# Two layers of a hybrid encoder on one core: a new order of the attention units, recurrence halves on alternating banks, identities scaled on GpSimd

**Trace summary.** The page is one execution under the profiler, slowest core; times in us unless marked ns, Lnnn a source line. Parts: engine busy times, 40 slices in busy tenths (PEclk is TensorE's granted clock), DMA queues, the critical chain, the costliest instruction groups (busy, mean ns, idle before and its releaser), DMA issues.

```text
span 2668.1 us, 47880 instructions
## 1 busy us (share of the span) xinstructions
PE 2520.3 (94%) x19186; PEld 2430.2 (91%) x19186; DVE 1257.1 (47%) x1645; ACT 775.0 (29%) x1107; POOL 263.8 (10%) x151
## 2 busy tenths in 40 slices
PE   5999999997789999999999999999967999999996
PEld 5999999986569999999999999999945799999996
DVE  6434335764544434335654343467445354343456
ACT  3212223523343212223232221234244332122232
POOL 3000004000004000003400000040000120000043
PEclk9999999997899999999999999999969999999998
DMA  3322223211002222222223222221100022222222
GB/s 130 114 79 79 87 79 103 72 41 37 1 9 72 87 87 79 87 79 95 85 72 111 84 81 79 87 87 64 58 12 1 33 80 87 79 86 80 79 94 83
DMA packets 58566, 195.97 MB, mean 73 GB/s; under 512 B 8944, under 2 KB 11248, under 8 KB 58296
## 3 DMA queue, kind: packets, MB, share of 16 engines
q1 hardware_dynamic: 56848, 190.70, 21.7%
q10 hardware_dynamic: 1584, 3.37, 0.4%
HBM read 190.16 MB, written 3.88 MB: 73 GB/s over the span
## 4 chain that ended last, share of the span: by engine, by line
PE 90%; DVE 7%; issue 2%; ACT 1%; DMA 0%; DVEq 0%; ACTq 0%
PE ps L1317 77%; PE ps L1590 3%; PE ps L1481 2%; DVE stat L1153 1%; PE ps L1566 1%; PE ps L1521 1%; PE ps L1562 1%; DVE scaled_id L1167 1%; DVE xg_lo L810 1%; DVE score L1144 1%; DVE fx L904 1%; PE ps L1587 1%; PE ps L1490 0%; PE ps L1546 0%; PE ps L1493 0%
## 5 line engine op out<-in xcount | busy, mean ns | idle before, releaser
L1317 PE MATMUL ps<-xg_hi,w_hi 128*128 128x288 f32 x3616 | 780.0, 297 | 32.4 <-DVE w_lo L786 28.1
L1317 PE MATMUL ps<-xg_hi,w_lo 128*128 128x288 f32 x3616 | 775.5, 296 | 0.0
L1317 PE MATMUL ps<-xg_lo,w_hi 128*128 128x288 f32 x3616 | 775.3, 296 | 0.0
L1317 PEld LDWEIGHTS ps<-xg_hi,w_hi 128*128 128x128 f32 x3616 | 583.8, 189 | 35.5 <-issue 28.1
L1317 PEld LDWEIGHTS ps<-xg_lo,w_hi 128*128 128x128 f32 x3616 | 583.9, 189 | 0.0
L1317 PEld LDWEIGHTS ps<-xg_hi,w_lo 128*128 128x128 f32 x3616 | 583.7, 189 | 0.0
L786 DVE TENSOR_TENSOR w_lo<-w_raw,w_hi 128x1024 fp32r<-128x1024 f32 x347 | 436.2, 1257 | 240.1 <-ACT w_hi L527 236.0
L527 ACT ACTIVATE w_hi<-w_raw 128x1024 fp32r<-128x1024 f32 x347 | 363.9, 1050 | 430.8 <-PE ps L1317 418.4
L1317 PE MATMUL ps<-hid_hi,w_hi 128*128 128x288 f32 x1664 | 356.4, 296 | 0.0
L1317 PE MATMUL ps<-hid_hi,w_lo 128*128 128x288 f32 x1664 | 356.4, 296 | 0.0
L1317 PE MATMUL ps<-hid_lo,w_hi 128*128 128x288 f32 x1664 | 356.2, 296 | 0.0
(11 more groups left out here) (208 smaller groups left out, 1875.9 us busy)
## 6 DMA issues: line engine op xcount, KB each, us to landing
w_raw<-w_all SPq DMA_DIRECT2D x347, 512.0 KB, 3.4
h<-x_t ACTq DMA_DIRECT2D x1, 2304.0 KB, 9.4
y_t<-y SPq DMA_DIRECT2D x8, 288.0 KB, 2.2
uq_w<-uq SPq DMA_DIRECT2D x2, 768.0 KB, 4.9
p_raw<-p_t SPq DMA_DIRECT2D x2, 576.0 KB, 6.4
ukv_w<-ukv SPq DMA_DIRECT2D x2, 384.0 KB
ckv<-ckv_c SPq DMA_DIRECT2D x2, 256.0 KB, 4.9
ckv_o<-ckv SPq DMA_DIRECT2D x2, 256.0 KB, 2.2
```

Source lines behind the costliest of these rows:

```text
L1317: ins = pe.matmul(ps[:, bank(u) + c, 0:HALF], w, m[:, k, c * HALF:(c + 1) * HALF], start=(k == kts[0] and i == 0), stop=(k == kts[-1] and ...
```

**Old kernel.**

- median of 3 runs: 2673.5 us (2671.33 to 2675.86)
- profiled execution, device time: 2670.47 us
- its span, first to last instruction: 2668.1 us
- TensorE busy: 2520.3 us, 94% of the span
- VectorE, ScalarE, GpSimd busy: 1257.1, 775.0, 263.8 us
- mean granted TensorE clock: 0.972 of full speed
- attention, first layer: from the start of H1 at 617.88 to the end at 794.02 us
- attention, second layer: 1929.57 to 2104.80 us

**Reference program.**

```
h = x + 1/2 * SwiGLU_1(rms(x))
a = rms(h) @ w_in                  # split into head groups A, B and C
A: latent attention (mla), 6 heads: softmax(q k^T * scale) v over all earlier chunks
B: sliding-window attention (swa), 6 q heads / 2 kv heads, ALiBi, sinks, window of 3 chunks
C: gated linear recurrence, 4 heads, chunks of 64:
     S_new = exp(GT) * S + sum_s k_dec[s] v[s];  o = (q e^G) S + (intra-chunk A) v
     o = rmsnorm(o) * silu(g)
h = h + concat(A, B, C) @ w_out
h = h + 1/2 * SwiGLU_2(rms(h))
h = h + sigmoid(rms(h) @ ple_gate) * (p @ ple_proj)
```

**Patch.** Five edits. (1) `by_half` interleaves the two head halves: first chunks 0 to 3 of the lower partitions alternate with chunks 4 to 8 of the upper, then the other way round. Chunks 0 to 3 lie in one PSUM bank and 4 to 8 in the other, so that the two halves never write one bank at the same time. Readers of such a pair of banks (take, head_out) have two instructions in place of one. (2) scores(0) and scores(1) stand before H1 in place of behind it, and scores(2) before turn(0). (3) In the loop over the units TensorE makes scores(u+3), then turn(u+1), in place of the reverse (except where a pair opens and at u = 8); VectorE makes invert(u+2), then bound(u+3), in place of the reverse. (4) `mean_squares` and its square roots move from before turn(0) to iteration u = 8, and use the score slots. (5) The multiplication that makes `scaled_id` moves from VectorE to GpSimd; VectorE keeps the reciprocals.

The diff, cut to its core (the notes behind @@ name the place):

```diff
@@ score_uses: the places of the two mean squares in the score slots
     for u in range(UNITS):
+        if u == MEAN_SQUARES + 3:
+            for j in range(2):
+                uses["M", j] = len(uses)
...
@@ where a chunk of a recurrence product lies in PSUM
+        def hg_chunks(b0, first, count):
+
+            at = 64 * (first - 4 if first >= 4 else first)
+            bank_no = b0 + (1 if first >= 4 else 0)
+            return ps[:, bank_no, at:at + 64 * count]
...
@@ ScalarE, head_out: two activations, one a bank
-                src = hg_flat(f"H{j}")
-                act.activation(hk[:, j, :], src[:, 0:TOK], ACT.Copy, scale=0.125).then_inc(O_out.sem, 2)
+                for first, count in ((0, 4), (4, 5)):
+                    ins = act.activation(hk[:, j, 64 * first:64 * (first + count)],
+                                         hg_chunks(hg_bank(f"H{j}"), first, count), ACT.Copy, scale=0.125)
+                ins.then_inc(O_out.sem, 2)
...
@@ ScalarE, attention
                 softmax_exp(L, 0)
                 softmax_exp(L, 1)
-
-                act.wait_ge(O_ms.sem, O_ms.at(L, 1))
-                for j in range(2):
-                    act.activation(halves(tmp[:, j, :]), ps[:, 4 + 2 * j:6 + 2 * j, 0:HALF], ACT.Sqrt,
-                                   bias=eps[:, 0:1]).then_inc(O_root.sem, 1)
                 copy_t(L, 0)
...
                         copy_t(L, u + 1)
+                    if u == MEAN_SQUARES:
+                        for j in range(2):
+                            x = X["M", j]
+                            made_wait(act, L, x)
+                            act.activation(halves(tmp[:, j, :]), s_pair(x)[:, :, 0:HALF], ACT.Sqrt,
+                                           bias=eps[:, 0:1]).then_inc(s_free[x % 2].sem, 2)
...
@@ VectorE, take: two instructions, one a bank
-                dve.copy_predicated(A[:, j, :, :],
-                                    mask[:, lv - 1, :].unsqueeze(1).to_broadcast([P, N_HG, HG_CHUNK]), src) \
-                   .then_inc(A_taken.sem, 1)
+                for first, count in ((0, 4), (4, 5)):
+                    src, dst = blocks64(hg_chunks(b0, first, count)), A[:, j, first:first + count, :]
...
+                        ins = dve.copy_predicated(dst, mask[:, lv - 1, :].unsqueeze(1)
+                                                  .to_broadcast([P, count, HG_CHUNK]), src)
+                ins.then_inc(A_taken.sem, 1)
...
@@ VectorE, invert
                 exp_wait(dve, L, u)
+                if u >= 2:
+                    dve.wait_ge(id_ready.sem, id_ready.at(L, u - 1))
                 dve.reciprocal(stat[:, b, 6:6 + n], stat[:, b, 4:4 + n]).then_inc(recip_done.sem, 1)
-                if u >= 2:
-
-                    dve.wait_ge(turned.sem, turned.at(L, u - 1))
-                dve.wait_ge(recip_done.sem, recip_done.at(L, u + 1))
-                dve.tensor_tensor(scaled_id[:, b, 0:n, :], ident[:, :].unsqueeze(1).to_broadcast([P, n, P]),
-                                  stat[:, b, 6:6 + n].unsqueeze(2).to_broadcast([P, n, P]), ALU.mult) \
-                   .then_inc(id_ready.sem, 1)
...
@@ VectorE, attention
+                    if u + 2 < UNITS:
+                        invert(L, u + 2)
                     if u + 3 < UNITS:
                         bound(L, u + 3)
-                    if u + 2 < UNITS:
-                        invert(L, u + 2)
                     head_norm(L, u)
...
@@ GpSimd: called for all 30 units after the copies of k_placed, before squares(L, 1, ...)
+            def scale_identity(L, u):
+
+                b, n = u % 2, 1 if unit(u)[2] == 4 else 2
+                if u == 0:
+                    pool.wait_ge(k_placed.sem, k_placed.at(L, 2))
+                else:
+                    pool.wait_ge(id_ready.sem, id_ready.at(L, u))
+                if u >= 2:
+
+                    pool.wait_ge(turned.sem, turned.at(L, u - 1))
+                pool.wait_ge(recip_done.sem, recip_done.at(L, u + 1))
+                pool.tensor_tensor(scaled_id[:, b, 0:n, :], ident[:, :].unsqueeze(1).to_broadcast([P, n, P]),
+                                   stat[:, b, 6:6 + n].unsqueeze(2).to_broadcast([P, n, P]), ALU.mult) \
+                    .then_inc(id_ready.sem, 1)
...
@@ TensorE, hgrn: the first two units' scores before the last recurrence step
+                if name == "H1":
+                    pe.wait_ge(drained.sem, drained.at(L, US["swq2"] + 1))
+                    by_itself(pe)
+                    scores(L, 0)
+                    scores(L, 1)
...
@@ TensorE, by_half
-                half(0, slice(0, 64)).then_inc(half_made.sem, 1)
-                pe.wait_ge(half_made.sem, half_made.at(L, half_count(at)))
-                by_itself(pe)
-                return half(1, slice(64, 128))
+                for step_no in range(2):
+                    parts = [range(0, 4), range(4, N_HG)]
+                    if step_no:
+                        parts.reverse()
+                        pe.wait_ge(half_made.sem, half_made.at(L, half_count(at)))
+                        by_itself(pe)
+                    for i in range(5):
+                        for a in range(2):
+                            if i < len(parts[a]):
+                                ins = half(a, slice(64 * a, 64 * a + 64), parts[a][i])
+                    if step_no == 0:
+                        ins.then_inc(half_made.sem, 1)
+                return ins
...
@@ TensorE, turn and attention
                 pe.wait_ge(id_ready.sem, id_ready.at(L, u + 1))
+                if u == 0:
+                    pe.wait_ge(O_out.sem, O_out.at(L, 4))
...
-                pe.wait_ge(drained.sem, drained.at(L, US["swq2"] + 1))
-                by_itself(pe)
-                scores(L, 0)
-                scores(L, 1)
-
-                mean_squares(L)
-                pe.wait_ge(O_root.sem, O_root.at(L, 2))
-                by_itself(pe)
+                scores(L, 2)
                 turn(L, 0)
-                scores(L, 2)
                 for u in range(UNITS):
-                    if u + 1 < UNITS:
+                    opens = opens_mla_pair(u + 3) or u == MEAN_SQUARES
+                    if opens and u + 1 < UNITS:
                         turn(L, u + 1)
+                    if u == MEAN_SQUARES:
+                        mean_squares(L)
                     if opens_mla_pair(u + 3):
                         project(L, unit(u + 3)[1])
                     if u + 3 < UNITS:
                         scores(L, u + 3)
+                    if not opens and u + 1 < UNITS:
+                        turn(L, u + 1)
                     weigh(L, u)
```

More of the change, by code:

```diff
@@ L1041, in states @@
                 dve.wait_ge(dS_made.sem, dS_made.at(L, 2))
-                d = [hg_flat(f"D{j}") for j in range(2)]
                 for c in range(N_HG - 1):
                     for j in range(2):
-                        dS = d[j][:, 64 * c:64 * c + 64]
+                        dS = hg_chunks(hg_bank(f"D{j}"), c, 1)
                         if c == 0:
@@ L1285, in _ @@
                         .then_inc(k_placed.sem, 1)
+                for u in range(UNITS):
+                    scale_identity(L, u)
                 squares(L, 1, lambda t: pool.wait_ge(drained.sem, drained.at(L, US[f"out{t}"] + 1)), "cq.norm")
@@ L1431, in hgrn @@
                     by_itself(pe)
[L1432 removed]
+                    by_half(L, 9 * n, lambda a, rows, c: state_parts(n, b0, rows, c)).then_inc(dS_made.sem, 1)
                 if kind == "L":
                     level(L, n, b0)
+                if name == "H1":
[3 more added lines that the diff above has]
+                    scores(L, 1)
                 if kind == "H":
@@ L1437, in hgrn @@
                     by_itself(pe)
-                    by_half(L, 9 * n + 8, lambda a, rows: heads(n, b0, rows)).then_inc(O_made.sem, 1)
+                    by_half(L, 9 * n + 8, lambda a, rows, c: heads(n, b0, rows, c)).then_inc(O_made.sem, 1)
             def by_half(L, at, half):
-                half(0, slice(0, 64)).then_inc(half_made.sem, 1)
-                pe.wait_ge(half_made.sem, half_made.at(L, half_count(at)))
-                by_itself(pe)
-                return half(1, slice(64, 128))
+                for step_no in range(2):
[11 more added lines that the diff above has]
+                return ins
             def half_count(at):
@@ L1453, in hg_out, with state_parts @@
             def hg_out(b0, rows, c):
-                return ps[rows, b0 + c // 8, 64 * (c % 8):64 * (c % 8) + 64]
-            def state_parts(j, b0, rows):
-                for c in range(N_HG):
-                    ins = pe.matmul(hg_out(b0, rows, c), kdT[rows, j, c, :], V[rows, j, c, :], start=True, stop=True)
-                return ins
+                return hg_chunks(b0, c, 1)[rows, :]
+            def state_parts(j, b0, rows, c):
+                return pe.matmul(hg_out(b0, rows, c), kdT[rows, j, c, :], V[rows, j, c, :], start=True, stop=True)
             def level(L, n, b0):
```

(23 more changed lines are left out.)

32 lines of the change are left out of this document (17 added, 15 removed).

**Forecast.** TensorE, busy 94% of the span, was taken as the bound, with waits on a ring between engines in attention. Terms of 13.7, 7.8, 16.4 and 13.7 made 51.6 us a layer, 103 for two: 2571 us, range 2540 to 2605.

**Effect.** The kernel now needs 4.3% less time.

| | before | after |
|---|---|---|
| median, range (4 runs each) | 2674.7 us (2671.3 to 2677.6) | 2558.9 us (2556.6 to 2560.3) |
| profiled execution, its span | 2670.5, 2668.1 us | 2559.2, 2557.4 us |
| TensorE busy | 2520.3 us, 94% | 2459.9 us, 96% |
| VectorE, ScalarE, GpSimd busy | 1257.1, 775.0, 263.8 us | 1233.3, 773.0, 297.8 us |
| mean granted TensorE clock | 0.972 | 0.985 |

The ratio after to before is 0.957, 95% interval 0.955 to 0.958: 115.7 us less, where 2571 us, 103 us less, had been forecast.

The account below looks back on a forecast made before the run.

Parts of the forecast that it names:

- the rows of the table: Four stages of a layer, forecast savings: recurrence beside the projection 13.7 us, H1 to turn(0) 7.8, swa units 16.4, mla units 13.7.
- the last step of the sum: From the profiled execution's forecast 2567 us to the median: 3.0 us added, giving 2570.5, forecast as 2571.
- The ring: Attention units: turn, scores, VectorE's bound, reciprocal, scaled identity, next turn, 5.77 us later; the new order takes turn off it.
- under 25 us: Sign in the profile after: TensorE's wait for the scaled identity falls from 66 us to under this.
- Edit 1: Recurrence beside the input projection: interleaved halves cut a step from 2.4 to 1.6 us, saving 13.7 us a layer.
- H1 to turn(0): Stretch from H1 to the first turn of attention: 15.6 us becomes 7.8, saving 7.8 us a layer.
- swa units: Thirteen attention units, 61.4 us a layer: wide 3.1 us, narrow 2.4; stage taken as 45, saving 16.4 us a layer.
- mla units: Later attention units, 99.2 us: three quarters of TensorE's 18.5 us idle saved, 13.7 us a layer, bounds 8 and 17.
- The GpSimd multiplication: Scaled identity made on GpSimd: 0.61 us interpolated, bounds 0.42 and 1.2, and not on the ring.
- the halves don't overlap: Rival, recurrence and H1: the queue serializes the two corners, costing 32 us, time 2603 us; chance 0.08.
- GpSimd and VectorE in each other's way: Rival, swa units: small copies at the bounds wait out multiplications, 9 us a layer, time 2589 us; chance 0.12.
- More than forecast: Rival: recurrence steps of 1.4 us and a clock that stays high in the swa units, time 2555 us; chance 0.15.

**Why the prediction was right, and where it was off.**

The saving was forecast at 103 us and came to 115.7. Of the 12 us between 2571 and 2558.9, 7.5 lie in the rows of the table (the swa and mla units gave 10.0 more than forecast, the other rows 2.6 less), and 3 in the last step of the sum: the median of before stood 3.0 us above its profiled execution, that of after 0.3 below.

- **The ring, and what breaks it.** Right. The wait for the identity fell as forecast (to 13.0, "under 25 us"), VectorE waits for the exponentials instead, and with both orders undone the gain is gone (with the identity back on VectorE as well, little more than edit 1's share is left, 38 us). What the prediction didn't say is that either order would have done.
- **Edit 1.** Right in mechanism and size: 13.7 forecast for the stage, 13.8 (14.0 from the same point) and 12.1 measured. The second layer has a stretch of lower clock in this stage (0.93 from 1785 to 1810 us, 1.00 before and behind), and its stage is 1.8 us longer than that of the first, which has none. Alone it gave 34.7 us, with the part of H1.
- **H1 to turn(0).** 7.4 and 7.1 for 7.8. H1 ran mostly at half clock (4.4 us, where I took 3.5); the rest of the term came to 3.8 us, where I had 4.3. The two nearly cancel, which is luck. The swap is worth little on balance: the mean squares paid at u = 8 are 3.9 us, as forecast (its reciprocal comes 6.9 us after the one before, in place of 3.0).
- **swa units.** Undersized, 16.4 for 19.5 and 17.4. The sum of that paragraph was 43.6 us; it was raised to 45 for a clock that changes levels. Measured: 41.9 and 42.9. The raise was wrong: with the shorter gaps the clock was higher (0.85 and 0.82, from 0.63 and 0.68). A wide unit came out at 3.0 for 3.1, a narrow one at 2.3 for 2.4.
- **mla units.** Undersized, 13.7 for 15.8 and 17.5, the latter beyond the upper bound of 17. "Three quarters of 18.5" was a guess, and it hit: the idle time fell from 18.5 to 4.7 us in both layers, 13.8. What the term left out is TensorE's own work, which fell from 80.7 to 78.6 and 76.9 us as the clock went from 0.97 to 0.98 and 1.00.
- **The GpSimd multiplication.** 0.61 us, as interpolated. That it hit so exactly is in part luck: the two rows that it was interpolated from are forms that read one tile, this one reads two. Against VectorE's 0.43 it is 1.4 times. The GPSIMD Engine Reference of the Trainium skill, section 4.1 (Engine selection), says about twice, 0.85 us by an estimate from it; here the measurement decides. The ratio depends on the form: in the kernel before, `acc<-acc,sq` of 576 columns takes 1.41 us at the least, 1.9 times the 0.76 us of VectorE's `val<-gate,val` (L861) of that width.
- **Rivals.** That the halves don't overlap is refuted by the steps of 1.6 us. GpSimd and VectorE in each other's way: not in this kernel, where 60 multiplications last at most 0.614 us, the small copies of the bounds among what runs beside them; but it does happen once VectorE's order is the old one, through the long `head_norm` instructions, which I hadn't looked at. The kernel before already showed it. The prediction read 1.15 and 2.14 us as one thing that varies; they are two forms, and the 2.14 is a mean of instructions that take from 1.41 to 2.49 us. Here is one of the long ones, which starts beside a split of weights, a VectorE instruction that reads two tiles of SBUF:

```profile
2120.38 1.23 DVE L786 TENSOR_TENSOR w_lo<-w_raw,w_hi 128x1024 fp32r<-128x1024 f32 x1 [1.07 <-ACT w_hi L527]
2120.39 2.49 POOL L1254 TENSOR_TENSOR acc<-acc,sq 128x576 f32<-128x576 f32 x1
```

- **The rival that came nearest.** "More than forecast" (2555), with its clock in the swa units but not its steps of 1.4 us.

**What to carry to other kernels.**

When engines take turns round a ring, write down for each engine which instruction stands ahead of which, and look for the one place where turning two round opens it; a second place adds little, and moving work to another engine pays only on a list that is on the ring (here the same move gained 12 us where it took work off the ring and lost 33 where it stayed on it). Allow for the clock beside a gap: in the stages where the waits became shorter TensorE's busy time fell by 2 to 7.5 us, and between the two kernels with both orders old the one with the longer waits had 4 to 6.5 more of it. Before small work is moved to GpSimd, look for long VectorE instructions with two inputs in SBUF near it in time.

**What the runs showed of the hardware.**

- Matmuls of 64 rows by 64 columns on two opposite corners of the array, alternating and with their results in two banks: 18 instructions in 0.80 us in place of 1.20. That is 0.044 us each, not half of 0.067.
- A GpSimd multiplication of 0.61 us takes 1.71 and 1.70 us beside VectorE instructions of 1.40 and 1.36 us with two SBUF inputs, one of 0.40 us takes 1.43 beside one of 1.34, and the 0.61 stay 0.61 beside a reciprocal of 3.73 us with one input.
- Gaps and clock moved together in the swa stage. With TensorE busy 34.2 of 41.9 us the granted clock was 0.85; busy 49.7 of 72.2 us, with as many instructions, it was 0.55. A change that shortened gaps gained more than the gaps, and one that lengthened them cost more. Which drives which wasn't separated, and the clock also moves where the code does not change: with edit 1 alone the unchanged swa stage took 60.2 us at 0.68 in one layer and 62.6 at 0.61 in the other.
